# A hybrid attention, recurrence and retention step: reordered copies in two attention loops, per-tile query evacuation, and alternating PSUM banks for the retention outputs

## The diff under test

The diff has three places. (1) Query evacuation: each group of four query tiles is copied from PSUM tile by tile, and TensorE waits for each tile's bank; the sums of squares of the queries wait for the squares piece by piece, with the group done first taken first. (2) Both attention loops: ScalarE copies the turned weights (`pta`) ahead of the exponentials of its step, VectorE copies `ptb` between taking the scores and scaling, and subtracts `mol` one step later; in the first loop the first part of the next key product moves into step 8. (3) Retention: the output and the turned keys of a head go to banks 6 and 7 for even heads and 1 and 2 for odd ones, the squares to one of two buffers, so that `retained` no longer waits for the norm of the head before; VectorE takes the next decayed scores ahead of the reciprocal; ScalarE rounds the output of head `h - 1` after the token copies of head `h + 1`. The reads of the mask and of other inputs stay.

```diff
+        osq2 = place("osq2", [P, 2, T], A + 14 * TB)
+        def squares_of(h):
+            return osq2 if h % 2 else osq
+        def out_bank(h):
+            return 1 if h % 2 else 6
...
 # ScalarE, attend
                 for s in range(8 + 3):
+                    if 2 <= s < 10:
+                        g = g0 + s - 2
+                        act.wait_ge(pt_psum, g + 1)
+                        if g >= 2:
+                            act.wait_ge(o_psum, g - 1)
+                        act.activation(pta[:, g % 2], ...).then_inc(pta_ready, 1)
                     if s < 8:
                         act.wait_ge(smax, g + 1)
                         ...Exp...
-                    if 2 <= s < 10:
-                        ...the same copy to pta...
...
 # ScalarE, retention
                 act.wait_ge(do_psum, h + 1)
-                act.activation(osq[:, :, LIVE], PS[:, 1:3, LIVE], ACT.Square).then_inc(osq_ready, 1)
+                b = out_bank(h)
+                act.activation(squares_of(h)[:, :, LIVE], PS[:, b:b + 2, LIVE], ACT.Square).then_inc(osq_ready, 1)
                 if h < 3:
                     tokens_first(h + 1)
+                if h:
+                    round_output(h - 1)
                 act.wait_ge(oms_psum, h + 1)
                 act.activation(osd[:, LIVE], PS[:, 0, LIVE], ACT.Sqrt, ...).then_inc(osd_ready, 1)
                 ...
-                act.wait_ge(od_ready, h + 1)
-                act.activation(moh[:, 8 + 2 * h:10 + 2 * h, LIVE], z2[...], ACT.Copy).then_inc(doh_ready, 1)
+            round_output(3)
...
 # VectorE, attend
-                for s in range(8 + 3):
+                for s in range(8 + 4):
                     if s < 8:
                         ...scores and minima...
-                    if 1 <= s < 9:
-                        ...scale the weights of s - 1...
                     if 2 <= s < 10:
                         ...copy ptb...
+                    if 1 <= s < 9 and (g0, s) != (0, 2):
+                        weights(g0 + s - 1)
+                    if g0 == 0 and s == 1:
+                        weights(1)
+                        ...copies of the query sums, in two parts...
-                    if s >= 3:
-                        ...mol of s - 3...
+                    if s >= 4:
+                        ...mol of s - 4...
...
 # VectorE, query evacuation
-                    dve.tensor_copy(qb[:, 4 * c:4 * c + 4, :], PS[:, 4:8, 0:T]).then_inc(qkv_evac, 1)
+                    for o in range(4):
+                        dve.tensor_copy(qb[:, 4 * c + o, :], PS[:, 4 + o, 0:T]).then_inc(qkv_evac, 1)
...
 # VectorE, retention
                 dve.scalar_tensor_tensor(so[:, h % 2], s0[:, :, h, :], ...).then_inc(st_sample, 1)
                 if h < 3:
                     state_queries(h + 1)
+                if h < 3:
+                    decayed_scores(h + 1)
                 dve.wait_ge(osd_ready, h + 1)
                 ch.link(dve.reciprocal(osd[:, LIVE], osd[:, LIVE]))
-                if h < 3:
-                    decayed_scores(h + 1)
                 ...norm, gate (od_ready)...
                 dve.wait_ge(doh_ready, h + 2)
                 dve.wait_ge(od_ready, h + 1)
                 dve.tensor_tensor(mol[:, 8 + 2 * h:10 + 2 * h, LIVE], dg, ..., ALU.subtract).then_inc(dol_ready, 1)
...
 # TensorE
             def query_sums():
-                pe.wait_ge(qkv_evac, 3)
-                pe.wait_ge(qb_sq, 3)
+                pe.wait_ge(qkv_evac, 10)
+                pe.wait_ge(qb_sq, 1)
                 ...four sums, qb_ms...
                 for j in range(8):
+                    pe.wait_ge(qb_sq, 2 + j // 4)
...
             def tokens_first(h):
                 if h:
                     pe.wait_ge(ktok_ready, h)
+                if h >= 2:
+                    pe.wait_ge(on_ready, 2 * h - 2)
...
             def retained(h):
-                if h:
-                    pe.wait_ge(on_ready, 2 * h)
-                else:
+                if h == 0:
                     pe.wait_ge(s0_in_s, 16)
+                pe.wait_ge(ktok_ready, h + 1)
...
             def output_squares(h):
                 pe.wait_ge(osq_ready, h + 1)
                 pe.wait_ge(st_sample, h + 1)
                 ...matmuls with ones into bank 0...
```

More of the change, by code:

```diff
@@ L477, in attend @@
                 for s in range(8 + 3):
+                    if g0 == 0 and s == 8:
+                        softplus_input()
+                        act.wait_ge(qb_taken, 1)
+                        act.activation(sdq[0:8], sdq[0:8], ACT.Sqrt, bias=gcol("eps", rows=slice(0, 8))
+                                       ).then_inc(qb_sd, 1)
+                    if 2 <= s < 10:
[3 more added lines that the diff above has]
+                            act.wait_ge(o_psum, g - 1)
+                        act.activation(pta[:, g % 2], PS[:, pb, :].rearrange("p (a b) -> p a b", a=4),
+                                       ACT.Copy).then_inc(pta_ready, 1)
                     if s < 8:
@@ L499, in attend @@
                                        ACT.Copy).then_inc(moh_ready, 1)
[L500 to L504, removed]
             def mlp(n, u_mlp, g_mlp, L, whole, ahead=None):
@@ L663, in _ @@
                     c = UQ_ORDER[k // 2]
-                    act.wait_ge(qkv_evac, k // 2 + 1)
+                    act.wait_ge(qkv_evac, 4 * (k // 2) + 4)
                     act.activation(sqq[:, 4 * c:4 * c + 4], qb[:, 4 * c:4 * c + 4, :], ACT.Square).then_inc(qb_sq, 1)
@@ L773, in tokens_first @@
                       for t, r in ((0, slice(0, 80)), (1, slice(0, P)), (2, slice(0, P)), (3, slice(0, 80)))]
[L774 to L778, removed]
+                b = out_bank(h)
+                act.activation(ktok[0:80, h % 2, 0, :], PS[0:80, b, 0:256], ACT.Copy, scale=kd[0])
+                act.activation(ksam[0:80], PS[0:80, b, 0:256], ACT.Copy, scale=kd[3])
+                act.activation(ktok[:, h % 2, 1, :], PS[:, b + 1, 0:256], ACT.Copy, scale=kd[1])
+                act.activation(ktok[:, h % 2, 2, :], PS[:, b + 1, 256:512], ACT.Copy, scale=kd[2])
+                act.activation(vtok[0:80, h % 2, 0, :], PS[0:80, b, 256:512], ACT.Copy)
                 act.activation(vtok[:, h % 2, 1:3, :], PS[:, 5, :].rearrange("p (a b) -> p a b", a=2),
@@ L788, in _, with round_output @@
                     gate_piece(c, j)
+            def round_output(h):
+                act.wait_ge(od_ready, h + 1)
+                act.activation(moh[:, 8 + 2 * h:10 + 2 * h, LIVE], z2[:, DG + 2 * h:DG + 2 * h + 2, LIVE],
+                               ACT.Copy).then_inc(doh_ready, 1)
             act.wait_ge(evac, G_CDIN + 12)
@@ L806, in _ @@
                     act.activation(sgd[:, 4:8, LIVE], z2[:, DG + 4:DG + 8, LIVE], ACT.Sigmoid).then_inc(silu_sig, 1)
-                act.wait_ge(od_ready, h + 1)
-                act.activation(moh[:, 8 + 2 * h:10 + 2 * h, LIVE], z2[:, DG + 2 * h:DG + 2 * h + 2, LIVE],
-                               ACT.Copy).then_inc(doh_ready, 1)
+            round_output(3)
             for c in range(4):
@@ L900, in attend, with weights @@
                 pb, ob = 4 - sb, 6 - sb
-                for s in range(8 + 3):
+                def weights(g):
+                    dve.wait_ge(p_ready, g + 1)
+                    ch.link(dve.reciprocal(rsum[:, g % 3, :], rsum[:, g % 3, :]))
+                    for q in range(3):
+                        seg = pr[:, g % 3, SEG[q]:SEG[q + 1]]
+                        e = dve.tensor_scalar(seg, seg, rsum[:, g % 3, q:q + 1], None, ALU.mult)
+                    e.then_inc(pn_ready, 1)
+                for s in range(8 + 4):
                     if s < 8:
@@ L931, in attend @@
                         dve.tensor_copy(ptb[NS_TOK:80, g % 2, 80:T], PS[NS_TOK:80, pb + 1, 80:T]).then_inc(ptb_ready, 1)
-                    if g0 == 0 and s == 9:
+                    if 1 <= s < 9 and (g0, s) != (0, 2):
+                        weights(g0 + s - 1)
+                    if g0 == 0 and s == 1:
+                        weights(1)
+                        dve.wait_ge(qb_ms, 1)
+                        dve.tensor_copy(sdq[0:8, 1], PS[0:8, 5, 0:T])
+                        dve.wait_ge(qb_ms, 2)
+                        dve.tensor_copy(sdq[0:8, 0], PS[0:8, 4, 0:T]).then_inc(qb_taken, 1)
+                    if s >= 4:
+                        g = g0 + s - 4
+                        dve.wait_ge(moh_ready, g + 1)
+                        dve.tensor_tensor(mol[:, h0 + s - 4, :], PS[:, ob + g % 2, 0:T],
+                                          moh[:, h0 + s - 4, :].bitcast(F32),
+                                          ALU.subtract).then_inc(mol_ready, 1)
+                    if g0 == 0 and s == 8:
                         dve.wait_ge(qb_sd, 1)
@@ L1179, in ab_piece @@
                     half_sines(rb4, qr, 2, 1, "qr")
-                if (g, j) == (7, 8):
+                if (g, j) == (7, 9):
                     dve.wait_ge(qb_sq, 1)
@@ L1370, in _ @@
                     state_queries(h + 1)
```

(64 more changed lines are left out.)

## What the kernel has to compute

```python
# layer 0, attention (both kinds), per head
s = einsum(q, k) * scale; s = where(mask, s, -inf)
p = softmax(s); o = einsum(p, v)                    # -> part of the input of w_out
qb = (rmsnorm(cqlat) @ w_uq); qn = rmsnorm(qb[..., :128]); qr = rope(rmsnorm(qb[..., 128:]))
# layer 1, retention, per head and chunk
o = (einsum(q, k) * decay) @ v + (q @ s) * inter
s = gamma**n * s + (k * kdec).T @ v
od = rmsnorm(o) * g_dn * silu(dg)                   # -> part of the input of w_out
# each layer
h = h + square(relu(rmsnorm(h) @ w_up)) @ w_down
```

## Baseline

| what | value |
|---|---|
| median of three runs | 2869.35 us (2869.24 to 2869.51) |
| profiled execution, its own time | 2871.04 us |
| span of the profiled execution | 2869.1 us |
| TensorE busy (matmul) | 2851.2 us, 99% of the span |
| VectorE busy | 1428.7 us, 50% |
| ScalarE busy | 1070.8 us, 37% |
| granted TensorE clock, mean | 0.999 |
| first attention loop, with its prologue | about 272 to 323 us from the start |
| second attention loop | about 345 to 390 us |
| retention loop | about 1806 to 1857 us |

### Its profile

One profiled execution on the slowest core, in us unless ns is written; L12 is line 12 of the kernel. 1 busy time (PEld: TensorE's weight loads), 2 busy tenths in 40 slices (PEclk: granted clock), 3 DMA queues, 4 the chain that ended last, 5 costly groups with the idle time before them and its releaser, 6 DMA issues.

```text
span 2869.1 us, 45023 instructions
## 1 busy us (share of the span) xinstructions
PE 2851.2 (99%) x18666; PEld 2806.6 (98%) x18666; DVE 1428.7 (50%) x1546; ACT 1070.8 (37%) x1236; POOL 186.4 (6%) x112
## 2 busy tenths in 40 slices
PE   9999999999999999999999999999999999999999
PEld 9997799999999999999999999899999999999999
DVE  7677645543443343344466774546444443444443
ACT  5334533332332233233335633434333333333332
POOL 2000002000000000000221241112000000000000
PEclk9999999999999999999999999999999999999999
DMA  6433024444444444444444444244444444444443
GB/s 232 138 114 110 30 89 140 143 143 140 146 141 141 145 140 141 145 140 141 145 148 155 152 148 148 95 162 147 149 153 147 154 147 152 150 149 153 147 152 136
DMA packets 112783, 405.25 MB, mean 141 GB/s; under 512 B 12656, under 2 KB 14752, under 8 KB 112480
## 3 DMA queue, kind: packets, MB, share of 16 engines
q1 hardware_dynamic: 108864, 392.64, 41.1%
q0 software_dynamic: 1616, 6.31, 0.6%
q10 hardware_dynamic: 2128, 3.66, 0.3%
HBM read 396.48 MB, written 6.09 MB: 140 GB/s over the span
## 4 chain that ended last, share of the span: by engine, by line
PE 97%; DVE 2%; ACT 1%; issue 0%; DMA 0%; ACTq 0%; DVEq 0%
PE PS L1411 31%; PE PS L1416 30%; PE PS L1415 30%; PE PS L1490 0%; ACT pr L483 0%; DVE pr L910 0%; DVE w_lo L843 0%; PE PS L1691 0%; DVE rb L1052 0%; PE PS L1488 0%; PE PS L1866 0%; PE PS L1474 0%; ACT w_hi L435 0%; PE PS L1738 0%; PE PS L1737 0%
## 5 line engine op out<-in xcount | busy, mean ns | idle before, releaser
L843 DVE TENSOR_TENSOR w_lo<-stage,w_hi 128x1024 fp32r<-128x1024 f32 x734 | 920.3, 1256 | 1197.0 <-ACT w_hi L435 1196.6
L435 ACT ACTIVATE w_hi<-stage 128x1024 fp32r<-128x1024 f32 x740 | 784.6, 1061 | 1634.3 <-PE PS L1416 1624.9
L1411 PE MATMUL PS<-xh,w_hi 128*128 128x336 f32 (+1 forms) x3264 | 1025.1, 314 | 1.0 <-DVE kk L1087 0.6
L1416 PE MATMUL PS<-xh,w_lo 128*128 128x336 f32 (+1 forms) x3248 | 1017.1, 313 | 0.0
L1415 PE MATMUL PS<-xl,w_hi 128*128 128x336 f32 (+1 forms) x3248 | 1015.6, 313 | 0.0
L1411 PE MATMUL PS<-hh,w_hi 128*128 128x336 f32 (+1 forms) x2032 | 635.7, 313 | 0.0
L1416 PE MATMUL PS<-hh,w_lo 128*128 128x336 f32 (+1 forms) x2032 | 635.0, 313 | 0.0
L1415 PE MATMUL PS<-hl,w_hi 128*128 128x336 f32 (+1 forms) x2032 | 634.1, 312 | 0.0
L1411 PEld LDWEIGHTS PS<-xh,w_hi 128*128 128x128 f32 x3264 | 613.1, 188 | 3.5 <-issue 1.1
L1415 PEld LDWEIGHTS PS<-xl,w_hi 128*128 128x128 f32 x3248 | 612.5, 189 | 0.4
L1416 PEld LDWEIGHTS PS<-xh,w_lo 128*128 128x128 f32 x3248 | 610.0, 188 | 0.0
(11 more groups left out here) (343 smaller groups left out, 1529.1 us busy)
## 6 DMA issues: line engine op xcount, KB each, us to landing
stage<-in_wstream SPq DMA_DIRECT2D x740, 512.0 KB, 3.3
out_s<-so POOLq DMA_DIRECT2D x8, 256.0 KB, 2.8
x<-in_x_in SPq DMA_DIRECT2D x6, 336.0 KB, 7.1
out_y<-x ACTq DMA_DIRECT2D x3, 672.0 KB, 3.9
dmask<-in_ret POOLq DMA_DIRECT2D x4, 352.0 KB, 5.7
stage<-in_wstream SPq DMA_DIRECT2D x4, 256.0 KB, 3.7
s<-in_s_in POOLq DMA_DIRECT2D x1, 1024.0 KB, 6.2
x<-in_x_in SPq DMA_DIRECT2D x4, 168.0 KB, 3.9
```

The source lines that it names most:

```text
L435: act.activation(w_hi[:, s, :], stage[:, s, :], ACT.Copy).then_inc(hi_ready, 1)
L843: dve.tensor_tensor(w_lo[:, s, :], stage[:, s, :], w_hi[:, s, :].bitcast(F32), ALU.subtract).then_inc(lo_ready, 1)
L1411: pe.matmul(out, wh, rh, start=first, stop=False)
L1416: mm = pe.matmul(out, wl, rh, start=False, stop=last)
```

## Measured

Run time stayed within half a per cent, up by 0.15%.

The changed kernel takes 2875.48 us (median of 18 runs, 2873.32 to 2876.97) against 2870.07 us for the kernel before (18 runs). The ratio is 1.0015, 95% interval 1.0008 to 1.0021: slower by about 4.3 us (the two medians alone lie 5.4 us apart), where no change (-0.2 us) was forecast. The change is small, but clear of the noise, and 2875.48 us lies 2 us above the forecast's range. The profiled execution took 2874.58 us, with a span of 2872.7 us.

What follows compares the result with a forecast made beforehand. TensorE was taken to bound the kernel almost everywhere, so only its waits could be won: -6.8 - 2.8 + 9.4 = -0.2 us, giving 2869.2 us, no change, with a range of 2864.0 to 2873.5 us.

Steps and rivals of the forecast that it cites:

- 6.8 us won in attention: Queries and attention: of 5.0 us on turned weights, 1.8 on last query squares and 0.9 on query banks, 6.8 go.
- 2.8 us won in retention: Retention: the 2.8 us that a head's output waits for the norm of the head before go.
- a new wait: Retention, heads 1 and 2: sums of squares start 4.7 us late, awaiting a sample state behind late rounding; 9.4 us lost.
- The rival: Retention: sample state comes earlier than traced; half the new wait shows, 2864.5 us, or none, 2859.8 us; chance of faster 0.18.

## Looking back

### Why the prediction was right on the mechanism and wrong on the sum

The forecast was no change, 2869.2 us, as the sum of three terms: 6.8 us won in attention, 2.8 us won in retention, and 9.4 us lost to a new wait there. The kernel came out 0.15% slower (interval 0.08 to 0.21%), about 4.3 us.

**The main cause is the new wait in the retention loop, and it was foreseen.** ScalarE rounds the output of a head only behind the token copies for a later head; VectorE, in program order, sits at the subtraction that needs this rounding before it takes the next sample state; TensorE's sums of squares use the same PSUM bank and wait for the state. The forecast was 4.7 us for each of two heads, 9.4 us; the trace has 4.58 and 4.57 us, 9.15 us. With the subtraction moved behind the sample state the waits are gone and the kernel is 0.29% faster than before (0.18 to 0.41%). With the rounding moved ahead of the copies instead, the waits shrink to 1.66 us each. With the retention part undone the kernel is 0.12% faster than before (0.02 to 0.21%). The rest of the retention part does what it was expected to: without the late subtraction the loop, from the first output product to the sums of squares of the last head, takes 41.54 us, against 46.53 before. (The banks, the second buffer and the earlier decayed scores were run together; their shares are not shown.)

**What failed in retention: idle time was priced as idle time alone.** The loop of the changed kernel takes 54.14 us. The loop without the waits and the two waits make 41.54 + 9.15 = 50.69; the other 3.45 us are matmuls at a lower clock behind the waits. The rows agree: the sums and scores behind the two waits took 0.56, 1.20, 1.10 and 0.46 us more from start to start than the same ones in the kernel with the subtraction moved, 3.3 us together. The forecast put this term at nothing, and gave no reason. Before, the clock had also fallen once in this loop, behind a wait of 1.41 us that ended at 1822.71 (two stretches of the kernel before; the clock is the third number from the end):

```profile
1822.70:1825.00 2.30, 2.29 (x10) 2.01 (x10) 2.10 (x1) 0.17 (x1) 2.30 (x3) 0.69 0.00 0
1825.00:1828.00 3.00, 3.00 (x15) 2.49 (x15) 1.62 (x3) 1.15 (x3) 1.41 (x4) 0.67 0.85 261
```

With the retention part undone it did not fall there, and the loop took 44.96 in place of 46.53 us. So the forecast of +6.6 us (9.4 - 2.8) stands against +7.6 for the loop: the 3.45 us at the lower clock were missing, and against them stood the 1.6 us that the kernel before lost in the same way, 0.6 us of smaller gains, and 0.25 us by which the new waits were shorter than forecast. That the two are only 1 us apart is in part luck: most of the 3.45 us, which were not in the sum, is cancelled by the other three terms.

**What failed in attention: the 6.8 us of 7.7.** All three waits went: 5.0 us on the turned weights, 1.8 on the last query squares, 0.9 on the query banks. But the trace gains 3.8 us, not 6.8. The step that failed is the estimate that 6.8 us go because neither VectorE nor ScalarE is full there. TensorE did gain time ahead of the loop and got to the end of the query sums 3.35 us earlier (277.02 against 280.37). VectorE did not come earlier: its own chain (weight split, rotation of the queries) lets it take the first scores at 275.26, against 275.24 before. It then scales two heads and copies the sums, and TensorE's first turning waits 2.8 us for the copies: it starts at 281.14, against 281.53 before. The rows, of the kernel before and then of the changed one:

```profile
275.24 0.30 DVE L910 CUSTOM_DVE_ANT_0 pr<-PS,biasA,tokA 128x208 f32<-128x208 f32 x1
...
280.37 1.32 PE L1654 MATMUL PS<-kA,zt 128*128 128x208 f32 x6
...
281.53 0.60 PE L1474 MATMUL PS<-cst,pr 128*128 128x128 f32 x4
```

```profile
275.26 0.30 DVE L935 CUSTOM_DVE_ANT_0 pr<-PS,biasA,tokA 128x208 f32<-128x208 f32 x1
...
277.02 1.32 PE L1685 MATMUL PS<-kA,zt 128*128 128x208 f32 x6
...
281.14 1.09 PE L1501 MATMUL PS<-cst,pr 128*128 128x128 f32 x4 [2.81 <-DVE sdq L953]
```

From the first query product to this turning TensorE takes 39.04 us, against 39.13: the 1.8 and 0.9 us won ahead of it are all but lost again in the new wait. What is left, 3.70 us, was won behind it. The total over a stage says nothing of the few microseconds at its entry, where VectorE was the chain. Behind that wait the clock fell too (0.54 in the stretch that followed), which cost 1.5 us: with the rounding put ahead of the token copies, a change that does not touch this loop, the clock stayed at 1.00, and the stretch of queries and attentions took 272.46 us in place of 273.98. With the copies ahead of the second head's scaling (and the retention part undone) the wait fell to 1.4 us, the next one rose by 0.6, and the stretch took 271.88 us: the order is worth 0.6 us, and VectorE's chain sets most of the rest. So of the 3.0 us that were missing the clock took 1.5 and the order 0.6; the last 0.9 us were not taken apart.

**The sum.** By the trace: -0.3 at the start, -3.8 in attention, +7.7 over recurrence and retention, together +3.6 us (2872.7 - 2869.1). By the forecast: -6.8 and +6.6. The larger miss is attention, 3.0 us; retention adds 1.1. The rival, that the sample state comes earlier than traced and half or all of the new wait is hidden, did not happen: 9.15 of 9.4 us showed.

**What stays open.** Whether a wait lowers the clock can't be read off its length. Over the traces of the six kernels here (before, changed, and four variants), and leaving out the wait at the very start, it fell behind both waits of 4.6 us, behind three of the four of 2.8 us, behind none of the three of 1.7 to 1.8 us, and behind two of the nine of 1.4 to 1.5 us. The 1.5 us of the first attention loop and the 3.45 us of the retention loop are what these traces lost, not a fixed cost of a wait. That the other runs lose time in the same way was not traced, but their mean granted clock speaks for it: of 28 runs of the kernel before, the 12 with a mean of 1.000 had spans of 2867.2 to 2868.9 us, the 15 with 0.999 had 2869.1 to 2871.0 us, and the one with 0.998 had 2873.3 us; of 18 runs of the changed kernel 17 had 0.998 or 0.997, with 2871.7 to 2875.0 us.

### What to carry to other kernels

When a step is moved later on one engine, list who waits for it in program order, and what that engine would have done next: here a low part that nobody needed yet held back a state that TensorE did need. The cure here was to move the consumer as far as the producer: with the subtraction behind the state TensorE's two waits of 4.6 us were gone, and the kernel went from 0.15% slower than before to 0.29% faster. And a wait that is taken from one engine is won only down to the next chain that enters the stage, as the 2.7 us ahead of the first turning show; look at when the other engines first arrive, not at their busy share.

### What the runs showed of the hardware

In these traces TensorE's granted clock fell right behind short waits between small matmuls, and in no other place. It was 1.00 ahead of a wait of 4.58 us and 0.63, then 0.75, behind it; behind one of 4.57 us it was 0.50, which is the lower of its two levels (1.2 GHz). The sums of squares then took 1.84 and 2.47 us in place of 1.24. A wait of 2.8 us in the first attention loop was followed by 0.54 in the changed kernel, and by 1.00, at the same place and the same length, in the run that only moved the rounding of the retention outputs, far behind that place. So the same wait has a price that differs from run to run, nothing in one and about 1.5 us in the other. The Trainium skill ("TensorE: Matmul & The Clock Gate", "What's actually happening") says that the slow state is the default and that activity releases it. It calls "run-variable" how many slow matmuls a kernel has at its start; behind the same wait in mid-kernel these two traces vary likewise, with 13 matmuls begun in 3.4 us at a clock of 0.54 and 24 at 1.00.
